# Last block reordered, expert pieces 3 to 5 in other places, and the router's sums in four column quarters

## The diff under test

The pieces 2 to 4 (the third to the fifth) get other places: the third goes to the place in `keep`, which is free after the first forward scan, the fourth and the fifth to places 8 and 7, and their waits follow. The forward recurrence keeps its gate in `memT` and no longer in `ffnbuf`; the router's weights move into a part of the constants that is no longer used. The backward `one_minus_square` comes after the evictions of `fa`, its square root on ScalarE after the first eviction of `fb`, and the low parts of the Fourier results between the scans. Logits and mean squares are made turned, in column quarters of 32: the weights (16 columns and 16 of zeros) are stationary, tokens move, and every fourth channel group adds into the same quarter; two products with a selecting matrix add the quarters and turn them (`ls`: 16 logits and the mean square). The factor is (mean square + eps) to the power -0.5 on GpSimd. Two row turns stand ahead of the affinities' turn, in place of one, and the first `keep_warm` has 8 products in place of 4.

```diff
-WARM = (4, 2, 3)
+WARM = (8, 2, 3)
...
+    c[:, C_SEL:C_SEL + NE + 1] = (i % CAP)[:, None] == np.arange(NE + 1)[None, :]
+    c[:, C_PART + NE] = 1.0 / D
...
         def wide(b):
-            w = (1, 2, 8, 7, None, 4, 6, 3, 0, 5)[b]
+            w = (1, 2, None, 8, 7, 4, 6, 3, 0, 5)[b]
...
-        plan("R7", 3, "act")
         plan("lo", 0, "dve")
+        plan("ls", 3, "dve")
...
                 if i == 2:
+                    sp.wait_ge(lru_in, 1)
+                if i == 3:
                     sp.wait_ge(tile_done, done("fb3"))
-                if i == 3:
+                if i == 4:
                     sp.wait_ge(lru_out, 2)
...
             def logits(b):
+
                 pe.wait_ge(x_ready, 4 * 7 + b + 1)
                 for k in (2 * b, 2 * b + 1):
-                    for t in range(TT):
-                        ins = pe.matmul(tbank("lo")[:, t * NE:(t + 1) * NE], xT[:, k, t * P:(t + 1) * P], rw[:, k, :],
-                                        start=(k == t == 0), stop=(k == KD - 1), skip_group_check=True)
+                    g = k % 4 * CAP
+                    pe.matmul(tbank("lo")[g:g + CAP, 0:T], rw[:, k, :], xT[:, k, :], start=(k < 4), stop=False,
+                              skip_group_check=True)
+
+            def mean_squares(b):
+
+                pe.wait_ge(nsq_done, 4 * 7 + b + 1)
+                for k in (2 * b, 2 * b + 1):
+                    g = k % 4 * CAP
+                    ins = pe.matmul(tbank("lo")[g:g + CAP, 0:T], mean_part, sq[:, k * T:(k + 1) * T], start=False,
+                                    stop=(k >= 4), skip_group_check=True)
                 return ins
...
             begin("lo")
-            for b in range(3):
-                logits(b)
-            begin("R7")
-            pe.wait_ge(sum_done, 8)
+            logits(0)
+            logits(1)
+            mean_squares(0)
+            mean_squares(1)
+            logits(2)
+            mean_squares(2)
+            logits(3)
+            end(mean_squares(3))
+            begin("ls")
+            pe.wait_ge(*out_of("lo"))
             for t in range(TT):
-                for half in range(2):
-                    ins = pe.matmul(tbank("R7")[:, t:t + 1], sq[:, half * T + t * P:half * T + (t + 1) * P], mean[:, 0:1],
-                                    start=(t == half == 0), stop=(half == 1), skip_group_check=True)
+                ins = pe.matmul(tbank("ls")[:, t * (NE + 1):(t + 1) * (NE + 1)], parts[:, t * P:(t + 1) * P], sel,
+                                start=(t == 0), stop=True, skip_group_check=True)
             end(ins)
-            end(logits(3))
             rows_back(0, 0)
+            rows_back(0, 1)
             pe.wait_ge(r_aff, 1)
...
-            rows_back(0, 1)
...
-            for dr in range(2):
-                r_, i_, a_, b_ = lru_bufs(dr)
+            def lru_root(dr):
+                b_ = lru_bufs(dr)[3]
                 act.wait_ge(l_m2, dr + 1)
                 act.activation(b_, b_, ACT.Sqrt, scale=-1.0).then_inc(l_root, 1)
+
+            lru_root(0)
...
+            act.activation(small[:, 46:47], epsc, ACT.Sqrt)
             for i in range(CT):
                 evac(f"fb{i}", hi(mixH)[:, CT + i, :])
+                if i == 0:
+                    lru_root(1)
...
+            act.activation(small[:, 46:47], epsc, ACT.Exp)
             feed(7, late=False)
-            evac("R7", rcol, tbank("R7")[:, 0:TT], ACT.Sqrt, bias=epsc)
...
                 link(dve.tensor_tensor(flat(b_), flat(b_), flat(i_), ALU.mult))
+                if dr:
+                    four_lows(2, 4)
                 for i in range(CT):
+                    if i == 2 and not dr:
+                        four_lows(0, 2)
...
+                    if i == 0 and not dr:
+                        ins.then_inc(lru_in, 1)
...
             scaled("fo3", four[:, 3, :])
-            one_minus_square(1)
             for i in range(CT):
                 for t in range(TT):
                     evac(f"fa{i}{t}", fab[:, i, t, :])
-            four_lows(0, 2)
+            one_minus_square(1)
             recurrence(0)
-            four_lows(2, 4)
             recurrence(1)
...
-            take(7, 0, 1.0)
-            take(7, 1, 1.0)
-            take(7, 2, 1.0)
-            add_squares(1)
-            take(7, 3, 1.0)
-            add_squares(2)
-            add_squares(3)
-            dve.wait_ge(*out_of("R7"))
-            dve.reciprocal(rcol, rcol).then_inc(r_done, 1)
...
+            for b in range(4):
+                take(7, b, 1.0)
+            evac("lo", parts)
+            both = tbank("ls")[:, 0:TT * (NE + 1)].rearrange("p (t e) -> p t e", t=TT)
+            dve.wait_ge(tile_done, done("ls"))
+            dve.tensor_scalar(rcol.unsqueeze(2), both[:, :, NE:NE + 1], EPS, None, ALU.add).then_inc(r_eps, 1)
+            dve.tensor_reduce(small[:, 40:42], both[:, :, 0:NE], AX.X, ALU.max, negate=True).then_inc(dve_out, 1)
...
+            pool.wait_ge(r_eps, 1)
+            pool.tensor_tensor(rcol, rcol, mhalf, ALU.pow).then_inc(r_done, 1)
```

More of the change, by code:

```diff
@@ L86 @@
 NVB = _pack([("ba_f", 4), ("ba_b", 4), ("bx_f", 4), ("bx_b", 4), ("lam_f", 4), ("lam_b", 4)])
-C_ID, C_ONES, C_BLK, C_ROT, C_CAUSAL, C_GMASK, C_IOTA, C_PIDX, C_EPS, C_MEAN = 0, 128, 256, 384, 512, 640, 768, 800, 801, 802
-NCONST = 930
+C_ID, C_ONES, C_BLK, C_ROT, C_CAUSAL, C_GMASK, C_IOTA, C_PIDX, C_EPS, C_MEAN, C_SEL, C_PART = 0, 128, 256, 384, 512, 640, 768, 800, 801, 802, 930, 947
+NCONST = 979
 NFOUR = 256 + 2 * T + 2 * T
@@ L291, in program @@
         rwg_done = sem("rwg_done")
+        rw_zero = sem("rw_zero")
+        r_eps = sem("r_eps")
+        mhalf_set = sem("mhalf_set")
         gel_done = sem("gel_done")
@@ L332, in program @@
         lru_out = sem("lru_out")
+        lru_in = sem("lru_in")
         tri_ready = sem("tri_ready")
@@ L506, in program @@
             plan(f"fb{i}", i, "act")
-        plan("R7", 3, "act")
         plan("lo", 0, "dve")
+        plan("ls", 3, "dve")
         plan("xr0", 4, "act")
+        plan("xr1", 5, "act")
         plan("aft", 1, "dve")
-        plan("xr1", 5, "act")
         plan("xr2", 6, "act")
@@ L695, in program @@
         work = view(E0 + 648, T)
+        parts = view(E0 + 648, T)
         mask = v3(E0 + 904, TT, NE)
         tri = view(E0 + 936, P)
-        rw = flat(memT)[:, 0:KD * NE].rearrange("p (k e) -> p k e", k=KD)
-        normf = flat(memT)[:, KD * NE:KD * NE + D]
-        gain2 = flat(memT)[:, KD * NE + D:KD * NE + D + KD]
+        rw = cst[:, C_BLK:C_BLK + 2 * P].rearrange("p (k e) -> p k e", k=KD)
+        sel, mean_part = cst[:, C_SEL:C_SEL + NE + 1], cst[:, C_PART:C_PART + CAP]
+        normf = flat(memT)[:, D:2 * D]
+        gain2 = small[:, 240:240 + KD]
+        mhalf = small[:, 248:248 + TT]
         mem_rows = slot(8).rearrange("p (t d) -> p t d", t=TT)
@@ L940, in lru_bufs @@
         def lru_bufs(dr):
-            r_i = (ffnbuf.rearrange("p (k t) -> p k t", k=KD), memhat)[dr]
-            return r_i[:, 0:CT, :], r_i[:, CT:KD, :], (mixH, mixT)[dr][:, 0:CT, :], (v3(8208, CT, T), conv)[dr]
+            i_ = (ffnbuf.rearrange("p (k t) -> p k t", k=KD), memhat)[dr]
+            return (memT, memhat)[dr][:, 0:CT, :], i_[:, CT:KD, :], (mixH, mixT)[dr][:, 0:CT, :], (v3(8208, CT, T), conv)[dr]
         @block.tensor
@@ L2007, in _ @@
             act.dma_start(fc, A["four"]).then_inc(four_loaded, 16)
-            act.dma_start(rw, A["w_router_2"].rearrange("(k p) e -> p k e", p=P)).then_inc(router_loaded, 16)
+            act.wait_ge(rw_zero, 1)
+            act.dma_start(rw[:, :, 0:NE], A["w_router_2"].rearrange("(k p) e -> p k e", p=P)).then_inc(router_loaded, 16)
             act.dma_start(gain2, A["norm2_g_2"].rearrange("(p k) -> p k", k=KD)).then_inc(gain2_loaded, 16)
@@ L2046, in _ @@
                 act.activation(hi(mixH)[:, 2 * h:2 * h + 2, :], gel[:, 2 * h:2 * h + 2, :], ACT.Copy).then_inc(lru_high, 1)
+            act.activation(small[:, 46:47], epsc, ACT.Exp)
             feed(7, late=False)
-            evac("R7", rcol, tbank("R7")[:, 0:TT], ACT.Sqrt, bias=epsc)
             act.wait_ge(r_max, 1)
             for t in range(TT):
-                ins = act.activation(aff[:, t, :], tbank("lo")[:, t * NE:(t + 1) * NE], ACT.Exp, scale=rcol[:, t:t + 1],
+                ins = act.activation(aff[:, t, :], tbank("ls")[:, t * (NE + 1):t * (NE + 1) + NE], ACT.Exp, scale=rcol[:, t:t + 1],
                                      bias=small[:, 40 + t:41 + t], accum_out=small[:, 42 + t:43 + t])
@@ L2656, in _ @@
             dve.tensor_scalar(tri, causal, -1.0, None, ALU.is_lt).then_inc(tri_ready, 1)
[L2658 to L2664, removed]
-            take(7, 0, 1.0)
-            take(7, 1, 1.0)
-            take(7, 2, 1.0)
-            add_squares(1)
-            take(7, 3, 1.0)
-            add_squares(2)
-            add_squares(3)
-            dve.wait_ge(*out_of("R7"))
-            dve.reciprocal(rcol, rcol).then_inc(r_done, 1)
[L2675 to L2678, removed]
+            for b in range(4):
```

(9 more changed lines are left out.)

## What the kernel has to compute

```python
def second_block(x, ...):
    h = rmsnorm_2(x, norm1_g)
    p = jnp.einsum('bsd,dn->bsn', h, w_in)               # 512 lru_x, 512 gate, 512 fourier
    c = centred_depthwise_conv(lru_x, conv_w, conv_b)
    h_f = rglru(c, ..., reverse=False)                   # a = exp(8 r log_sigmoid(lam)),
    h_b = rglru(c, ..., reverse=True)                    # b = sqrt(1 - a*a) * (i * c), scan
    y_lru = gelu(lru_gate) * (h_f + h_b)
    y_four = fourier_mix(four_in)                        # real part of an FFT over tokens and channels
    x = x + einsum(concat([y_lru, y_four]), w_out)
    h2 = rmsnorm_2(x, norm2_g)
    x = x + expert_choice_moe(h2, ...)
    return rmsnorm_2(x, normf_g)

def expert_choice_moe(h, w_router, w_gate, w_up, w_down):
    logits = jnp.einsum('bsd,de->bse', h, w_router)      # 16 experts
    aff = jax.nn.softmax(logits, axis=-1)
    gate, idx = lax.top_k(scores, 32)                    # 32 tokens for each expert
    # each expert: silu(x @ w_gate) * (x @ w_up) @ w_down, 24 MB of weights, gated and added back
```

## The kernel as it stood

| | before |
| --- | --- |
| median of 3 runs | 2135.44 us (2134.47 to 2136.34) |
| the profiled execution's own time | 2136.09 us |
| span of its trace | 2134.3 us |
| TensorE busy | 1850.5 us, 87% |
| VectorE, ScalarE, GpSimd busy | 807.2, 599.6, 130.7 us |
| chain that ended last, by engine | PE 56%, DMA 38%, DVE 3%, ACT 2% |
| HBM read | 601.81 MB |

### Its profile

One profiled execution on the slowest core, in us unless ns is written; L12 is line 12 of the kernel. 1 busy time (PEld: TensorE's weight loads), 2 busy tenths in 40 slices (PEclk: granted clock), 3 DMA queues, 4 the chain that ended last, 5 costly groups with the idle time before them and its releaser, 6 DMA issues.

```text
span 2134.3 us, 30771 instructions
## 1 busy us (share of the span) xinstructions
PE 1850.5 (87%) x13318; PEld 1371.7 (64%) x13318; DVE 807.2 (38%) x945; ACT 599.6 (28%) x699; POOL 130.7 (6%) x137
## 2 busy tenths in 40 slices
PE   7999999999999999899999987677777667777776
PEld 7999997999999997599999922222213212222221
DVE  6556557755756564766568500000000000000000
ACT  5334547433433354643347300000000000000001
POOL 3100002400000000220002000000000000000000
PEclk9999999999999999999999888887788888879688
DMA  6555452555545554065565899999999999999998
GB/s 228 191 193 171 158 180 86 187 180 177 197 161 193 194 171 138 21 207 171 185 201 173 373 408 429 427 428 428 428 430 429 428 428 429 428 429 428 428 429 348
DMA packets 182536, 603.93 MB, mean 283 GB/s; under 512 B 11952, under 2 KB 139440, under 8 KB 158016
## 3 DMA queue, kind: packets, MB, share of 16 engines
q1 hardware_dynamic: 180128, 600.40, 72.7%
q10 hardware_dynamic: 2080, 1.96, 0.3%
q0 software_dynamic: 256, 0.52, 0.1%
HBM read 601.81 MB, written 1.05 MB: 282 GB/s over the span
## 4 chain that ended last, share of the span: by engine, by line
PE 56%; DMA 38%; DVE 3%; ACT 2%; issue 1%; SPq 0%; ACTq 0%; DVEq 0%
DMA bulk<-in_w_up 21%; PE ps L1018 19%; PE ps L1030 11%; DMA bulk<-in_w_down 8%; DMA bulk<-in_w_gate 8%; PE ps L1190 3%; PE ps L1567 3%; PE ps L1593 2%; PE ps L988 2%; DMA bulk<-in_ffn_w_up 2%; PE ps L1084 1%; PE ps L1085 1%; PE ps L1083 1%; PE ps L1093 1%; PE ps L1095 1%; PE ps L1094 1%
## 5 line engine op out<-in xcount | busy, mean ns | idle before, releaser
L1567 PE MATMUL ps<-bulk,keep 128*32 128x512 f32 x1872 | 299.0, 774 | 188.9 <-DMA bulk<-in_w_up 122.0
L1018 PE MATMUL ps<-part,part 128*128 128x256 f32 x3840 | 460.9, 280 | 0.4 <-DVE part L2144 0.2
L1018 PEld LDWEIGHTS ps<-part,part 128*128 128x128 f32 x3840 | 456.3, 189 | 1.2 <-DVE part L2144 1.0
L1567 PEld LDWEIGHTS ps<-bulk,keep 128*32 128x32 f32 x1872 | 59.6, 128 | 413.9 <-issue 157.1
L2144 DVE TENSOR_TENSOR part<-bulk,part 128x2048 fp32r<-128x2048 f32 x88 | 204.0, 2360 | 256.1 <-ACT part L1659 255.3
L1030 PE MATMUL ps<-part,part 128*128 128x256 f32 x2112 | 255.4, 280 | 2.1 <-DVE keep L2246 1.1
L1030 PEld LDWEIGHTS ps<-part,part 128*128 128x128 f32 x2112 | 251.6, 188 | 2.5 <-ACT keep L1735 1.3
L1659 ACT ACTIVATE part<-bulk 128x2048 fp32r<-128x2048 f32 x86 | 160.2, 1911 | 256.3 <-DMA bulk<-in_ffn_w_up 249.8
L2727 DVE TENSOR_TENSOR keep<-keep,ps 128x512 f32<-128x512 f32 x16 | 11.0, 688 | 548.5 <-PE ps L1567 548.5
L1593 PE MATMUL ps<-bulk,keep 128*32 128x512 f32 x864 | 118.1, 680 | 24.5 <-DMA bulk<-in_w_down 24.0
L2153 DVE TENSOR_TENSOR part<-bulk,part 128x2048 fp32r<-128x2048 f32 x46 | 105.4, 2306 | 46.2 <-ACT part L1674 46.0
(11 more groups left out here) (293 smaller groups left out, 2175.5 us busy)
## 6 DMA issues: line engine op xcount, KB each, us to landing
bulk<-in_w_gate SPq DMA_DIRECT2D x59, 2048.0 KB, 40.8
bulk<-in_w_up SPq DMA_DIRECT2D x58, 2048.0 KB, 40.3
bulk<-in_w_down SPq DMA_DIRECT2D x53, 2048.0 KB, 40.4
bulk<-in_ffn_w_gate SPq DMA_DIRECT2D x44, 1024.0 KB, 7.5
bulk<-in_ffn_w_up SPq DMA_DIRECT2D x44, 1024.0 KB, 10.0
bulk<-in_ffn_w_down SPq DMA_DIRECT2D x44, 1024.0 KB, 5.1
keep<-in_w_down SPq DMA_DIRECT2D x10, 2048.0 KB, 40.0
bulk<-in_w_out SPq DMA_DIRECT2D x16, 1024.0 KB, 5.0
```

What stands on the lines that cost most here:

```text
L1018: ins = pe.matmul(y, w_, x_, start=(k == m == 0), stop=(k == KD - 1 and m == 2))
L1567: ins = pe.matmul(ps[j * CAP:(j + 1) * CAP, half, :], xe[:, k, :], w[:, kk, j * HALF:(j + 1) * HALF], start=(k == 0), stop=(k == KD - 1))
```

## On the chip

Run time stayed within half a per cent, down by 0.31%.

The change makes the kernel faster: 2129.71 us (median of 8 runs, 2127.99 to 2132.28) against 2136.15 us (8 runs beside them, 2133.91 to 2138.63), a ratio of 0.9969 with a 95% interval of 0.9960 to 0.9978. That is 6.4 us by the medians and 6.6 us by the ratio. On another chip the same kernel after, timed again, gave 0.9971 [0.9959, 0.9983].

What follows compares the result with a forecast made beforehand. The prediction took the expert weight stream as the bound from about 1200 us, its end set by the first piece's first use. Mixer 2.4 - 0.5 plus router 1.3 gave 3.2 us: 2132.1 us, range 2129.6 to 2134.8.

Steps and rivals of the forecast that it cites:

- That the weight stream bounds, and the end is set by the first use of a piece: From about 1200 us, expert weights bind at 428 GB/s; when the first expert's first piece is used sets the end.
- the new places fill the earlier hole of the stream and are worth nothing alone: Between 1180 and 1200 us (about 7 us empty): fifth piece starting early fills most; alone, only longer wait for first use.
- The new mixer order: Backward gate's 1 - a*a behind evictions of first Fourier products: stretch up to router starts 2.4 us sooner, less about 0.5.
- The router, forecast at 1.3 us: Router's chain to the affinities: ready over 1 us sooner, counted as 1.3 us with two row turns and eight warming products.
- The way to a slower end: GpSimd's power takes several microseconds or recurrences finish late: first use about 2 us later, 2137.5 us; slower given 0.07.

## Afterwards

### Why the gain was twice the forecast

**The main cause of the outcome.** The kernel got 6.6 us faster (ratio 0.9969) because TensorE comes to the first expert piece earlier, and the place for an eleventh piece is free earlier: this piece is asked for at 1228.77 us before and 1220.63 us after, and from there to the end it is 905.5 and 905.7 us in the two traces. Of these 8.14 us, 1.41 are scatter ahead of the changed code, 1.94 come from the mixer's new order, and 4.79 from the stretch between the output projection and the eleventh piece. The largest part of that last number is TensorE's clock, about 4.1 us: the clock was at half (0.50) for 6.8 us in the old router and for another 6.8 us in the gather and the first pieces, and nowhere between 1200 and 1240 us in the trace after. The shorter chain of the new router is the remaining 0.66 us.

**That the weight stream bounds, and the end is set by the first use of a piece: right.** The stream runs at 428 GB/s in both kernels, and the end follows the eleventh piece's issue, as long as the stream has run dry before it.

**That the new places fill the earlier hole of the stream and are worth nothing alone: the first half held, with one slip; the second was not tried.** The rate from 1180 to 1200 us rose from 278 to 421 GB/s. The prediction let a fifth piece start before the recurrences are done. It is the fourth: asked for at 1192.4 us before and 1179.56 after, while the fifth still waits for the recurrences' end (1188.14). With the old places back and all else new the kernel took 2132.49 us, 0.9980: without the places 2.3 us of the gain are lost, since the stream is then bound by its own start and its empty stretch is gone (415 GB/s against 339 between 1220 and 1230 us). The new order alone gave 0.9988, order and router 0.9980, order and places 0.9983, all three 0.9969. Router and places together bring more than the sum of what each brings on top of the order (0.0019 against 0.0008 and 0.0005), which fits two limits side by side. But the intervals are about 0.0009 each way and leave this a tendency. The new places without the new order and router were not run.

**The new mixer order (the backward gate's 1 - a*a behind the evictions of the first Fourier products), forecast at 2.4 less 0.5 us: the size was right, the reason for the 0.5 wrong.** The output projection ended 1.94 us earlier in the trace, and the kernel with the new order alone took 2134.38 us, 0.9988, where 0.9991 had been expected. The evictions did start 2.40 us earlier. But I took 0.5 us off because the low parts of the Fourier results now queue behind two scans, and that cost nothing: the projection has no wait and takes 23.38 us as before. What capped the gain is that TensorE was still busy with the first Fourier products. Only its old wait of 1.76 us could go, and the 0.17 us by which the next products now overlap the end of these. That the size agrees is luck in part.

**The router, forecast at 1.3 us: the step that failed.** I took the chain's waits from the trace and added them up as if TensorE's clock were given, and that stretch brought 4.79 us in the traced pair. The trace of before has the granted clock at 0.50, that is 1.2 GHz of 2.4, for 6.8 us in the old router and for 6.8 us in the gather and the first pieces. From the first router product to the eleventh piece's issue it was 22.93 us before and 18.14 after. The kernel before, changed only so that its logits and mean squares move 128 columns, had the clock at 1.00 in its trace and took 18.80 us. Set against it, the 4.79 us divide so: the first fall cost 1.6 us up to the gather (14.73 against 13.15), the second 2.55 in the gather and the first piece (8.20 against 5.65), and the shorter chain is worth 0.66, half of the 1.3 that I gave it (the affinities' turn starts 0.87 us sooner behind the first router product, not over 1).

Two things go with the clock, and neither is proved to be its switch. First, the old router's narrow products. All three traces that have them (logits of 16 columns, mean squares of 1) show a fall in the router, and none of the other eight does, with tokens or 128 columns moving. Second, the eight warming products, which I counted only as a delay. With four of them the new router's kernel took 2132.51 us, with none 2134.39, with eight 2129.89 and, in the first comparison, 2129.71 (ratios 0.9979, 0.9985, 0.9971 and 0.9969). Without them nothing in the dependencies is later (TensorE even waits 2.12 us for VectorE), but the gather takes 6.60 us in place of 3.73, mostly at half the clock. Between none and eight the difference is shown, on one chip; between four and eight it is likely, as the intervals overlap. In the old router with wide products, eight in place of four brought 1.7 us by the medians of two chips (2133.11 and 2131.37) but only 0.4 by the ratios. And eight don't guarantee the clock: with the old places it fell for 3.4 us at the first pieces in spite of them, and with four it fell at the gather or the first pieces in three of six traces and not in the other three.

In the runs without warming products two of eleven took about 2130 us and nine about 2134.5; the trace, of one of the nine, has the clock at half from 1215.6 to 1225.8 us. The Trainium skill, "TensorE: Matmul & The Clock Gate", section "Part 1: The HAM clock gate (the "warmup" mystery)", says that half rate is the default state and activity releases it, and that where the transition falls differs from run to run. That the same program comes out in two groups agrees with it, though the two fast runs were not traced. In the trace of before the clock averaged 0.68 and 0.66 in two stretches in which the records have TensorE busy for 10 of 10 us. The Trainium skill, on the same page, section "HAM oscillation — how this bites in real kernels", puts such falls down to gaps in which TensorE idles; this trace differs.

**What stays open.** Each trace shows one execution and its course of the clock, and the courses vary: the old narrow router was at half clock for 3.4 us in one trace and for 6.8 in two others, and then again at the gather in only one of the three. So how the gain of the router's stretch divides in the median run is known only through times: about 3.0 us for router and warming together (0.9983 with the old router and four products, 0.9969 with the new one and eight), of which going from four to eight products is 2.1 to 2.8 with the new router, with overlapping intervals. Whether wide logits matter for the time isn't shown: in both pairs of kernels in which only they changed, the difference lies inside the intervals, and the trace with the clock at 1.00 is of the fastest of eleven runs. Why the clock falls where the records leave no gap stays open too.

**The way to a slower end.** I had feared a slow power on GpSimd or late recurrences. The power took 0.72 us, VectorE waited 0.88 us for it, and the recurrences' results were done at about 1188.1 us, while the projection, 1179.2 to 1202.5 us, has its second half from about 1190.9.

**The forecast.** 2132.1 us as the likeliest, with 2129.6 to 2134.8 as its range: the time lies just inside, but the expected gain was half of the measured one, and faster by over 0.2% was given only 0.33. The sum had no term for the clock, so that the time fell inside the range is luck.

### What to carry to other kernels

When a serial stretch of small products decides when a long stream can go on, read the granted clock of that stretch before adding up waits: a fall to half can hide more there than the dependencies do. Here it was about 4.1 of 4.8 us. Filling TensorE's wait with spare products cost nothing on the path, as VectorE was the later one, and eight in place of none were worth 3.0 us by the ratios and 4.5 by the medians, more than the new chain (1.1 to 1.5 us beside the old one with the same eight). But try how many it takes: four gave about half of that. And take more than one trace before believing a course of the clock. Where two limits stand side by side (here the stream's own start and the first freed place), move both: each alone gave a part.

### What the runs showed of the hardware

- The clock fell to 0.50 in stretches in which TensorE's records leave no gap: at products of 16 and 1 columns with 128 rows of stationary tokens (before, from 1209.6 us), and at the gather with 32 columns each (before, from 1223.3 us). A trace with waits of 1.11 and 0.34 us in the router and 128 columns in place of those 16 and 1 stayed at 1.00. So busy in the records was no sign that the clock holds, and a wait of 1 us no sign that it falls.
- The kernel without warming products ran in two groups: 9 of 11 runs were 3.6 to 5.5 us slower than the other two. The one that was traced, of the nine, had the fall.
- At the full clock the 32 records of the gather took 3.73 us, with a fall in it 4.50 to 6.60 us; the 32 products of the first two expert pieces took 3.64 against 5.68 to 6.18 us.
- GpSimd raised 128x2 values to the power -0.5 in 0.72 us, with 0.88 us of wait seen by VectorE, in place of a square root on ScalarE with two table loads of 1.28 us around it.
